# Eight modulation chunks of layer 1 computed in its local attention instead of in the norm between the layers

### What does this kernel compute?

```python
m_lat = jnp.split((silu_c @ w_ada[layer] + b_ada[layer])[:, None, :], 6, axis=-1)
m_ctx = jnp.split(silu_cc @ w_ada[layer] + b_ada[layer], 6, axis=-1)
pl = project_heads(modulate(h_lat, m_lat[0], m_lat[1]) @ w_in[layer], ...)
...   # linear, differential and local (sliding window) attention
h_lat_mid = post_norm(h_lat, y_lat, m_lat[2], ln_g[layer, 0], ln_b[layer, 0])
h_lat_next = swiglu_sublayer(h_lat_mid, m_lat[3], m_lat[4], m_lat[5], ...)
```

### Which lines change?

The norm between the layers computes no chunks any more. Local attention has the buffers for four chunks; in layer 0 it has none to do, in layer 1 one of the eight chunks for each query tile, done in slot 0 of the tile's first group (m = 2b), between the scores and the turn of that slot. It is laid out as in the first stage, on four column groups, but with a stationary of 32 columns, of which 30 are zero (`cs`), and with its product in the bank of `O` that the tile's output takes later. VectorE adds the bias (128 x 128) a slot later, ScalarE issues four stores two slots later, and the tile's first weigh waits for the row. SP issues the first four weight loads with their 16 bias loads after the queries of tile 1, and each further one after the queries of tile b. GpSimd clears `cs` and the bias buffer and copies `silu(c)`, in both layers, ahead of its own loads.

```diff
 # norm_tiles
-        chunked = modulated and not attn
+        chunked = kind == "input"
 # sliding_window_attention
+        AR = 4
+        W = sb(nm + "ada_w", [P, AR, KT, BANK])
+        B = sb(nm + "ada_b", [P, AR, P])
+        R = sb(nm + "ada_rows", [P, AR, P])
+        cs = sb(nm + "ada_c", [P, KT, 32])
...
+        if layer == 0:
+            chunks, shares = [], [0] * len(tiles)
+        else:
+            chunks = [(1, c) for c in range(4, ADA_CHUNKS)]
+            shares = [1] * len(tiles)
...
+        def chunk_of(m, c):
+            b, k = m // 2, c // 2
+            return sum(shares[:b]) + k if m % 2 == 0 and 0 <= m < NG and k < shares[b] else None
 # SP
+            def load_chunk(n):
+                l, c = chunks[n]
+                if n >= AR:
+                    sp.wait_ge(product_done, n - AR + 1)
+                    sp.wait_ge(row_done, n - AR + 1)
+                cols = slice(c * BANK, (c + 1) * BANK)
+                sp.dma_start(W[:, n % AR, :, :], t["w_ada"][l].rearrange("(k p) n -> p k n", p=P)[:, :, cols]).then_inc(w_in[n % AR], 16)
+                for j in range(4):
+                    part = slice(c * BANK + j * P, c * BANK + (j + 1) * P)
+                    sp.dma_start(B[32 * j:32 * j + 2, n % AR, :], t["b_ada"][l:l + 1, part].to_broadcast([2, P])).then_inc(w_in[n % AR], 16)
+
+            sp.wait_ge(c_set, 2)
             for b, tile in enumerate(tiles):
...
+                if b == 1:
+                    for n in range(min(AR, len(chunks))):
+                        load_chunk(n)
+                if b >= 2:
+                    for n in chunks_at(b - 2):
+                        if n + AR < len(chunks):
+                            load_chunk(n + AR)
...
 # GpSimd
+            pool.memset(cs[:, :, :], 0.0).then_inc(c_set, 1)
+            pool.memset(B[:, :, :], 0.0).then_inc(c_set, 1)
+            pool.wait_ge(c_set, 2)
+            pool.tensor_copy(cs[:, :, 0:2], res["silu_c"][:, :, :]).then_inc(c_set, 1)
             pool.dma_start(vT[:, :], t["proj"][T_SV * P:(T_SV + 1) * P, :]).then_inc(v_in, 16)
 # TensorE, in weigh(b, c)
+                if c == 0 and shares[b]:
+                    pe.wait_ge(row_done, chunks_at(b)[-1] + 1)
+            def modulation_chunk(b, n):
+                pe.wait_ge(w_in[n % AR], 80 * (n // AR + 1))
+                pe.wait_ge(c_set, 3)
+                if b >= 2:
+                    pe.wait_ge(o_done, b - 1)
...
+                for kt in range(KT):
+                    for j in range(4):
+                        mm = pe.matmul(O[32 * j:32 * j + 32, b % 2, k * P:(k + 1) * P], cs[:, kt, :], W[:, n % AR, kt, j * P:(j + 1) * P],
+                                       start=(kt == 0), stop=(kt == KT - 1))
+                mm.then_inc(product_done, 1)
...
                 if j < units_of(n):
                     score(n, j)
+                if c % 2 == 0 and chunk_of(m, c) is not None:
+                    modulation_chunk(m // 2, chunk_of(m, c))
                 if c < turns_of(m):
                     turn(m, c)
 # ScalarE, last in the slot two after the chunk's
+            def store_chunk(n):
+                l, c = chunks[n]
+                act.wait_ge(row_done, n + 1)
+                for j in range(4):
+                    part = slice(c * BANK + j * P, c * BANK + (j + 1) * P)
+                    act.dma_start(t["mod"][l, :, part], R[32 * j:32 * j + 2, n % AR, :]).then_inc(row_out[n % AR], 16)
 # VectorE, last in the slot after the chunk's
+            def row(b, n):
+                k = n - chunks_at(b)[0]
+                dve.wait_ge(product_done, n + 1)
+                if n >= AR:
+                    dve.wait_ge(row_out[n % AR], 64 * (n // AR))
+                dve.tensor_tensor(R[:, n % AR, :], O[:, b % 2, k * P:(k + 1) * P], B[:, n % AR, :], ALU.add).then_inc(row_done, 1)
```

More of the change, by code:

```diff
@@ L1410, in sliding_window_attention @@
         stored = [sem(f"stored{s}") for s in range(2)]
+        c_set, product_done, row_done = sem("c_set"), sem("product_done"), sem("row_done")
+        w_in = [sem(f"ada_w_in{s}") for s in range(AR)]
+        row_out = [sem(f"ada_row_out{s}") for s in range(AR)]
         block = ctx.enter_context(nc.Block())
@@ L1414, in sliding_window_attention, with chunks_at @@
         heads = t["heads"]
+        if layer == 0:
[3 more added lines that the diff above has]
+            shares = [1] * len(tiles)
+        def chunks_at(b):
+            first = sum(shares[:b])
+            return range(first, first + shares[b])
+        def chunk_of(m, c):
+            b, k = m // 2, c // 2
+            return sum(shares[:b]) + k if m % 2 == 0 and 0 <= m < NG and k < shares[b] else None
         def by_act(x):
@@ L1454, in _ @@
                                  heads[part, HEAD_SQ:HEAD_SQ + 4 * P, tile * P:(tile + 1) * P].rearrange("(a p) n -> p a n", p=64)).then_inc(tile_in[b % 2], 16)
+                if b == 1:
[5 more added lines that the diff above has]
+                            load_chunk(n + AR)
+            for b in (len(tiles) - 2, len(tiles) - 1):
+                for n in chunks_at(b):
+                    if n + AR < len(chunks):
+                        load_chunk(n + AR)
         @block.gpsimd
         def _(pool):
+            pool.memset(cs[:, :, :], 0.0).then_inc(c_set, 1)
+            pool.memset(B[:, :, :], 0.0).then_inc(c_set, 1)
+            pool.wait_ge(c_set, 2)
+            pool.tensor_copy(cs[:, :, 0:2], res["silu_c"][:, :, :]).then_inc(c_set, 1)
             pool.dma_start(vT[:, :], t["proj"][T_SV * P:(T_SV + 1) * P, :]).then_inc(v_in, 16)
@@ L1517, in weigh @@
                 mm.then_inc(pv_done, 1)
+            def modulation_chunk(b, n):
[4 more added lines that the diff above has]
+                k = n - chunks_at(b)[0]
+                if k:
+                    pe.wait_ge(row_done, n)
+                for kt in range(KT):
[3 more added lines that the diff above has]
+                mm.then_inc(product_done, 1)
             for s in range(len(slots)):
@@ L1583, in _ @@
                     store((n - LAG - 1) // 2)
+                _, _, m, c = slots[max(s - 2, 0)]
+                if s >= 2 and c % 2 == 0 and chunk_of(m, c) is not None:
+                    store_chunk(chunk_of(m, c))
+            for s in range(AR):
+                act.wait_ge(row_out[s], 64 * len(chunks[s::AR]))
             for s in range(2):
@@ L1639, in _ @@
                     take(m, c)
+                if s >= 1 and c % 2 == 0 and chunk_of(m, c) is not None:
+                    row(m // 2, chunk_of(m, c))
 def differential_attention(nc, t, res, layer, tiles):
```

1 line of the change is left out of this document (added).

### What does the profiler show before the change?

The page is one execution under the profiler, slowest core; times in us unless marked ns, Lnnn a source line. Parts: engine busy times, 40 slices in busy tenths (PEclk is TensorE's granted clock), DMA queues, the critical chain, the costliest instruction groups (busy, mean ns, idle before and its releaser), DMA issues. The chain is left out here.

```text
span 4262.2 us, 52025 instructions
## 1 busy us (share of the span) xinstructions
PE 3553.8 (83%) x19550; PEld 2828.6 (66%) x19550; DVE 1611.0 (38%) x2555; ACT 1299.4 (30%) x2242; POOL 1434.5 (34%) x951
## 2 busy tenths in 40 slices
PE   6799596878686999999995599596966969999991
PEld 2488386555475888888881387385654758888881
DVE  2104553756472221121126404555845621222215
ACT  2211274765442011101103311375844321111111
POOL 1211242763344223323322311244923433333331
PEclk8899697788898999999997799698988979999996
DMA  8423312113331111111105323312033311111112
GB/s 287 151 86 116 100 26 64 30 37 84 102 105 58 40 40 39 34 34 44 39 15 202 132 90 111 95 31 71 15 88 90 99 59 50 49 49 49 43 36 93
DMA packets 151200, 318.19 MB, mean 75 GB/s; under 512 B 12105, under 2 KB 72489, under 8 KB 151057
## 3 DMA queue, kind: packets, MB, share of 16 engines
q1 hardware_dynamic: 128304, 260.20, 19.6%
q10 hardware_dynamic: 19072, 44.60, 2.8%
q0 software_dynamic: 3680, 11.47, 1.0%
HBM read 250.20 MB, written 66.03 MB: 74 GB/s over the span
## 5 line engine op out<-in xcount | busy, mean ns | idle before, releaser
L2061 POOL TENSOR_TENSOR ffn_wlo<-ffn_raw,ffn_whi 128x1024 fp32r<-128x1024 f32 x132 | 314.6, 2390 | 800.3 <-ACT ffn_whi L2032 800.3
L2125 DVE TENSOR_TENSOR ffn_hid<-ffn_up,ffn_silu 128x512 f32<-128x512 f32 (+1 forms) x110 | 70.2, 638 | 1049.0 <-PE ffn_up L127 1022.9
L2032 ACT CAST ffn_whi<-ffn_raw 128x1024 fp32r<-128x1024 f32 x132 | 136.4, 1048 | 945.1 <-PE ffn_acc L127 467.4
L2130 DVE TENSOR_TENSOR y<-ffn_acc,y 128x512 f32<-128x512 f32 x396 | 273.8, 691 | 266.8 <-PE ffn_acc L127 266.8
L125 PE MATMUL ffn_gate<-second_uhi,ffn_whi 128*128 128x512 f32 (+1 forms) x880 | 325.9, 370 | 37.3 <-POOL ffn_wlo L2061 37.3
L126 PE MATMUL ffn_gate<-second_ulo,ffn_whi 128*128 128x512 f32 (+1 forms) x880 | 325.3, 370 | 0.0
L127 PE MATMUL ffn_gate<-second_uhi,ffn_wlo 128*128 128x512 f32 (+1 forms) x880 | 325.1, 369 | 0.0
L126 PE MATMUL ffn_up<-second_ulo,ffn_whi 128*128 128x512 f32 (+1 forms) x880 | 323.9, 368 | 0.0
L125 PE MATMUL ffn_up<-second_uhi,ffn_whi 128*128 128x512 f32 (+1 forms) x880 | 323.8, 368 | 0.0
L127 PE MATMUL ffn_up<-second_uhi,ffn_wlo 128*128 128x512 f32 (+1 forms) x880 | 323.7, 368 | 0.0
L125 PE MATMUL ffn_acc<-ffn_whi,ffn_hhi 128*128 128x512 f32 x792 | 308.2, 389 | 0.0
(11 more groups left out here) (270 smaller groups left out, 8157.8 us busy)
## 6 DMA issues: line engine op xcount, KB each, us to landing
ffn_raw<-w_ffn_dram SPq DMA_DIRECT2D x132, 512.0 KB, 3.6
in_raw<-w_in_dram SPq DMA_DIRECT2D x42, 512.0 KB, 3.5
norm_input_ada_w<-w_ada_dram SPq DMA_DIRECT2D x10, 2048.0 KB, 9.2
norm_ffn_ada_w<-w_ada_dram SPq DMA_DIRECT2D x8, 2048.0 KB, 8.0
proj_scratch<-in_stage ACTq DMA_DIRECT2D x20, 640.0 KB, 2.9
ada_w<-w_ada_dram SPq DMA_DIRECT2D x6, 2048.0 KB
gla_kq<-proj_scratch SPq DMA_DIRECT2D x32, 320.0 KB
swa_qhl<-heads_scratch SPq DMA_DIRECT2D x36, 256.0 KB
```

Source lines behind the costliest of these rows:

```text
L2032: act.copy(whi[:, j % 3, :], raw[:, j % 3, :]).then_inc(w_hi, 1)
L2061: pool.tensor_tensor(wlo[:, j % 3, :], raw[:, j % 3, :], whi[:, j % 3, :].bitcast(F32), ALU.subtract).then_inc(w_ready, 1)
L2125: dve.tensor_tensor(hf[:, c, 0:tn], UP[:, c, 0:tn], sg[:, c, 0:tn], ALU.mult).then_inc(mul_done, 1)
L2130: dve.tensor_tensor(Y[:, tt, cols], ACC[:, half, :], Y[:, tt, cols], ALU.add).then_inc(y_added, 1)
```

### What were the times without the change?

| | us |
|---|---|
| median of three runs | 4262.75 |
| profiled execution | 4264.5 |
| its span | 4262.2 |
| norm between the layers, from its first DMA issue to its last product on GpSimd | 2247.4 to 2404.2 |
| local attention of layer 1, from its first DMA issue to its last output copy | 3115.9 to 3275.4 |

### What was predicted before the run?

TensorE is busy 83% of the span, and both stages lie on the end-to-end path. Tile 0 1.5, seven tiles 15.75, query wait 1.0, norm start -5.3: +12.95 us, so 4262.75 becomes 4275.7, range 4264 to 4287.

### What happened to the run time?

Run time stayed within half a per cent, up by 0.5%.

The changed kernel takes 4281.41 us, median of 5 runs (4278.11 to 4283.8), where the kernel before, run beside it, takes 4259.08: ratio 1.005, 95% interval 1.0036 to 1.0065. It is slower, by 22.3 us between the medians and 15 to 28 by the interval. I had forecast 4275.7, 13 us slower, with a range of 4264 to 4287. The sign was right, and most of the loss lies where I put it, in local attention of layer 1; the size was short by about 9 us, and two of the places that add to it I had put at nothing.

What follows compares the result with a forecast made beforehand.

Steps and rivals of the forecast that it cites:

- The periods of the norm give 0: Norm between the layers: removing the chunks' rows leaves tile periods unchanged, as the row hides in a wait; 0 us.
- Rival A: Norm: the row is on VectorE's path, giving back 5.4 us more, with cheaper chunks; about 4263 us; chance 0.08.
- rival E: Norm: an engine finds a new wait, one more GpSimd and VectorE collision a tile; +10 us, 4285; chance 0.04.
- The start of the norm, -5.3: Start of the norm: without the early weight load the constants land sooner and VectorE is released earlier; -5.3 us.
- A chunk on TensorE, 1.95: Local attention of layer 1, slot 0: 64 records and a change of shape add 1.95 us of TensorE a chunk.
- rival D: Chunks in layer 1's attention: four column groups do not overlap with 32-column stationaries; +47 us, 4310; chance 0.02.
- ScalarE's stores, 0.3 a tile: Local attention of layer 1: four stores a chunk delay the third exponential and VectorE's shift; 0.3 us a tile.
- The query wait at tile 2, 1.0: Local attention of layer 1: tile 2's query load lands behind four weight loads; 1.0 us, bounds 0 and 9.
- rival C: Local attention of layer 1: weight loads hold up tile 2's queries by 9 us; in all +21, 4284; chance 0.14.
- GpSimd's set-up, 0 twice: Local attention, both layers: clears and the silu(c) copy before the values' load, about 1 us, are hidden; 0 twice.
- Nothing behind the norm changes: Input projection and gated linear attention of layer 1, after the norm: length forecast unchanged, 0 us.
- Rival B: Local attention of layer 1: TensorE's 1.95 us vanish in the chain behind, leaving 0.5 a tile; 4261.5; chance 0.06.

Runs made afterwards that it cites:

- e4_load_late: Kernel before, chunks kept in the norm, with its first weight load issued only after the stage's constants landed; mean 4257.6 us against 4261.6 before.
- e3_no_chunks: Kernel before without the last eight chunks anywhere, their modulation columns copied from layer 0 at the norm's end; mean 4261.9 us against 4261.6 before.
- e1_two_first: Changed kernel with two weight loads behind the queries of tile 1 and two behind those of tile 2; mean 4279.3 us against 4261.6 before.
- f1_both: Changed kernel with two weight loads instead of four ahead of tile 2's queries, GpSimd's set-up behind its loads, layer 1 only; mean 4278.1 us against 4263.0 before.
- f2_both_slot4: As f1_both, with the chunk before the turn of slot 4 of the even group instead of slot 0; mean 4267.3 us against 4263.0 before.
- e2_setup_late: Changed kernel with GpSimd's clears and silu(c) copy behind its loads, layer 1 only, SyncE waiting before its first weight load; mean 4283.1 us against 4261.6 before.
- f3_two_loads: As e4_load_late, but only the first two weight loads are made and all eight chunks multiply them; mean 4256.1 us against 4263.0 before.
- g1_matmuls_alone: As f3_two_loads, keeping only the norm chunks' 64 matmuls and two weight loads, modulation columns copied from layer 0; mean 4256.9 us against 4260.9 before.
- g2_loads_alone: As g1_matmuls_alone without the matmuls: only the first two weight loads stay, and nothing reads them; mean 4259.5 us against 4261.9 before.
- f4_no_chunks_again: As e3_no_chunks, with the copy of the modulation columns issued at the norm's start instead of its end; mean 4257.7 us against 4263.0 before.

### Why was the prediction right or wrong?

- **The periods of the norm give 0: right.** 13.58 and 13.56 us without a row. Rival A, that the row was on VectorE's path, falls by this. So does rival E, as no new collision shows: the later periods are 11.69, 12.13, 12.40 and 12.08 us in the changed kernel and 11.69, 12.15, 12.40 and 12.08 before.
- **The start of the norm, -5.3: right in mechanism, 0.9 too much.** The changed kernel gives 4.4, and e4_load_late and e3_no_chunks 4.5 each; the other kernels without the early load give 3.5 to 4.4. I put the release at 2260.5; by the stage's start it came 14.1 us in, which on the clock of before is 2261.5, later than I said and inside my bound of 3 to 6.5.
- **A chunk on TensorE, 1.95: right.** From the last score matmul (3183.86) to the turn (3186.01) TensorE takes 2.15 us, where without a chunk it takes 0.18: 1.97 us a chunk. So the column groups overlap and rival D falls. Its price, by the way, was too low for its own condition: 6.8 us for each of eight chunks gives about +54 and not +47. The Trainium skill (TensorEngine Tiling (Array Packing), Key Properties) says that a change of tiling mode drains the array; the trace agrees as far as gaps show, 0.26 us from the last score to the chunk, where 0.18 to the turn is usual.
- **ScalarE's stores, 0.3 a tile: too high.** The period grew by 2.02 in the steady tiles, 0.05 more than the chunk. My sum for eight chunks and stores was 17.25; e1_two_first and f1_both, which have no query wait, took 156.5 and 156.4 us from the first score where the kernel before took 139.8, so it is 16.7. The steady tiles cost less than my 2.25, and part of that comes back at the end: a period of 16.20 became 18.61, one of 14.93 became 17.12, and one of 10.75 became 11.34.
- **The query wait at tile 2, 1.0: the term that missed.** It is 3.9 us, and 1.5 more in the chunk behind it at the lower clock, which I had not counted at all; e1_two_first shows 5.8 for both. This is rival C, to which I gave 0.14; it came at 5.4 of the 9 us that I priced it at, and its total of 4284 is nearer to the measured one than mine. Two of my three numbers held. The four weight loads were through 23.1 us after the first score (my sum: 22.3), and the score was due 25.4 after it (25.3). What I had wrong is the time of the query load itself: 6.2 us behind the weights instead of 2 to 4. The Trainium skill (DMA: Bandwidth & Descriptors, Queues, rings and completion order) says that each DMA engine takes the descriptors of a ring in order; the trace agrees, as the query packets start at about 3157.3, when the 2 KB packets ahead run out.
- **GpSimd's set-up, 0 twice: wrong in layer 0, about 1.4 us by two traces against ten.** I argued that the values have time, and they do: they come 5 us later and still ahead of the queries. The queries come later too, though SyncE issues them no later. By which way is open.
- **Nothing behind the norm changes: wrong, 3.4 us.** I had noted that TensorE's clock may stay low without the chunks and asked only whether the norm's own transposes suffer. They don't. By the twelve traces the stages behind it do; 1.3 of the 3.4 us go with the moment at which the clock rises in the projection, the rest is without a cause.
- **Rival B, that the chunk vanishes in TensorE's wait: false at slot 0, true to 0.90 us at slot 4.** Its deciding point was rightly named, the turn that waits for VectorE's copy; f2_both_slot4 moves the chunk there.

The new sum: 16.7 for the chunks, 5.8 for the query wait, 1.4 for the set-up, 3.4 behind the norm, -4.4 for its start: +22.9 us. Measured: +22.3 between the medians, +21.4 between the means. The terms were taken from this kernel's own stages, so the agreement is in part built in. The other kernels are the check (differences to the kernel before, us):

| kernel | by the terms | measured |
|---|---|---|
| e1_two_first | +17.1 | +17.7 |
| e2_setup_late | +21.5 | +21.5 |
| f1_both | +15.7 | +15.1 |
| f2_both_slot4 | +6.7 | +4.3 |
| e4_load_late | -4.5 | -4.0 |
| f3_two_loads | -3.6 | -6.9 |
| g1_matmuls_alone | -3.5 | -4.0 |
| g2_loads_alone | -0.5 | -2.4 |
| e3_no_chunks | -1.1 | +0.3 |
| f4_no_chunks_again | -0.6 | -5.3 |

Six of ten agree within 1.5 us. f4_no_chunks_again and f3_two_loads are off by 4.7 and 3.3, more than their runs explain well; all four that are further off are faster than the terms say. So the large terms stand, and terms of 1 to 3 us stay uncertain.

### What carries over to other kernels?

Work that lies beside a fuller engine can be free, as here, and then taking it away earns nothing; look first for what its presence costs elsewhere, here one early load ahead of the stage's constants, which one wait cures without moving anything. If work must be moved onto TensorE, put it in front of the instruction for which TensorE waits, not at the loop's convenient slot: 0.90 us a chunk instead of 2.02. And before loads are queued ahead, list what stands behind them on that queue, when it is due, and how long its own transfer takes.

### What did the hardware show that I had not expected?

- With TensorE at work in one stage the next ones took 509.2 us instead of 512.6 for the same instructions, four traces against eight, with a granted clock of 0.77 or 0.51 in the stage ahead. That the matmuls are the cause, and not their loads, rests on g1_matmuls_alone and g2_loads_alone, one trace each. How it acts is not shown, beyond 1.3 us that go with the clock in the projection.
- A wait of 3.89 us on TensorE was followed by a granted clock of 0.50 and 64 records in 3.48 us instead of 1.95 (3.91 and 3.22 us in e2_setup_late): such a wait cost more than its length.
- Linear attention of layer 0 took 246.8 to 253.7 us in twelve traces of the same code. Behind its first score, local attention of layer 1 repeats to 0.6 us.
- Four bias loads of 1 KB held SyncE for 5.1 us behind a weight load; in the steady tiles the same four take 1.3 us.
